# Two halo tokens of a gated convolution: four 32-column tiles of plain fp32 on the raw weights

## The chip, the cores and the metric

The kernel runs on all 8 cores of one Trainium2 chip (two dies of four cores). The metric is the device time of the slowest core, in microseconds (us). Each core works alone on its own 128 of the 1024 tokens; the cores exchange nothing.

## The reference, cut to what matters

A decoder block: RMS norm, one wide projection, a short gated convolution beside sliding-window attention, a merge by gates, and a SwiGLU feed-forward. The part that the change touches is the convolution's input. The convolution has three taps, so the first tokens of a core need the product `cc * cx` of the two tokens before its own. These two are called the halo.

```python
h = rms_norm(x, g_mix[l])
proj = jnp.einsum('bsd,dn->bsn', h, w_in[l])
cb, cc, cx, q, k, v, gate_c, gate_a = jnp.split(proj, SPLIT_POINTS, axis=-1)
conv_y = cb * causal_depthwise_conv(cc * cx, conv_w[l])   # CONV_K = 3
...
merged = jax.nn.sigmoid(gate_c) * conv_out + jax.nn.sigmoid(gate_a) * attn_out
x = x + jnp.einsum('bsd,de->bse', merged, w_o[l])
```

## The kernel before, in words

All weights come from memory once, as a stream of 36 chunks (`STREAM`, 2 MB each, the last smaller) in the order in which they are used: kv, cc0, cx0, q0, q1, cc1, cx1, cb0, cb1, the gates, the output projections, then the feed-forward (g, u and d chunks). cc and cx have two chunks of 512 output columns each, so the halo is needed in four chunks: cc0, cx0, cc1, cx1.

A chunk goes through four hands. SyncE issues two loads of 1 MB into one of six slots `w_raw` (`load_weights`, L278; it waits until TensorE has finished the chunk six places earlier). ScalarE rounds it into `w_hi` (`split_high`, L667; three slots). VectorE computes `w_lo = w_raw - w_hi` (`split_low`, L918), and `w_lo` lies in the same memory as `w_raw`: the raw chunk is overwritten half by half. TensorE multiplies (`k8`, L380, and `k4`, L400) in fp32r, three products for each of the 8 feature tiles: `a_hi*w_hi`, `a_lo*w_hi`, `a_hi*w_lo`. That is 24 matmuls of 128x512 a chunk. A half of a chunk is four feature tiles, 12 matmuls; `between` is work put between the halves.

The halo before: ScalarE lays two columns of hi and two of lo for each feature tile into `halo`, the other 124 of 128 columns being zero. After its own 24 matmuls each of the four chunks gets 16 more (8 tiles by `w_hi`, 8 by `w_lo`) into the bank `halo_out`. ScalarE scales four rows of it into `halo_c` (`leave_halo`, L654 by `copy`), TensorE turns those by eight transposes (`turn_halo`, L540), and VectorE adds hi and lo rows and multiplies cc by cx (`gate_halo`, L994 to L998). Its result is wanted only by `add_taps`.

Around it lies attention, on all engines in fixed orders. TensorE: `score(g)` (L504), `turn_probs(g)` (L438) in the middle of a later chunk, `weigh_values(g)` (L524). VectorE: `softmax_start(g)` (L1005 to L1013), `softmax_end(g)` (L1018 to L1023, frees `turn_probs(g)`), `mask_probs(g)`, `gate_u`, `add_taps` (L1040). ScalarE: a copy of the scores (L765), the exponentials (L772), and copies out of PSUM (L654). Every engine works through its own list in order, so one that waits holds up all that is behind it. VectorE's list before, from the middle of the attention's start on:

```python
split_after("cx0")      # q1 second half, cc1 first half
gate_halo(0)
split_after("q0")       # cc1 second half, cx1 first half
split_low(AT["cx1"], 4, 8)
softmax_start(0)
split_low(AT["cb0"], 0, 4)
softmax_end(0)
```

Then follow start 1, two halves of weights, end 1, mask 0, `gate_u(1)`, start 2, two halves, `gate_halo(1)`, end 2, mask 1, `add_taps(0)`, start 3, two halves, end 3.

Of the kernel before, what the change touches and what calls it, by code (L numbers as in the profile page):

```python
# [23 lines left out]
P = 128  # L24
# [14 lines left out]
HALO_TOKENS = TAPS - 1  # L39
HALO_ROWS = 2 * HALO_TOKENS  # L40
ROT = HEAD // 4
# [11 lines left out]
for _p in range(1, PAIRS - 1):  # L53
# [31 lines left out]
FIRST_TABLE = {"ident": P, "gains": 2 * KT}  # L85
TABLE = {"keep_cur": P, "take_cur": P, "halo_rows": P, "prev_bias": 1, "rope_cos": 2 * ROT,
         "rope_sin": 2 * ROT, "conv_w": TAPS * KT, "sinks": N_HEADS}


def columns(tensor, widths):  # L90
    at = 0
    for width in widths.values():
        yield tensor[:, at:at + width]
        at += width


def block_kernel(nc, x_own_d, xt_own_d, xt_prev_d, w_stream, g_final_d, first_table_d, table_d, out_d):
    with ExitStack() as ctx:
        def sb(name, shape, dt=F32):
            return ctx.enter_context(nc.sbuf_tensor(name, shape, dt))  # L100

        def sem(name):
            return ctx.enter_context(nc.semaphore(name))
# [37 lines left out]
        squares = sb("squares", [P, KT, P])  # L141
        halo = nc.alloc_sbuf_tensor_at("halo", [P, KT, P], F32R, offset=at)
        tanh_c = sb("tanh_c", [P, D])
        merged = tanh_c
        x_gain = tanh_c
        halo_c = tanh_c[0:HALO_ROWS, :].rearrange("p (w n) -> p w n", w=2)
        branch = pt_cur[0][:].rearrange("p t q -> p (t q)")
# [10 lines left out]
        ident, gain = columns(first_table, FIRST_TABLE)  # L158
        keep_cur, take_f, halo_rows, prev_bias, rope_cos, rope_sin, taps, sink = columns(table, TABLE)
        rope_cos, rope_sin = (t.rearrange("p (w r) -> p w r", w=2) for t in (rope_cos, rope_sin))  # L160
# [8 lines left out]
        rstd_halo = sb("rstd_halo", [P, 1])  # L169
        halo_lo, halo_sum = (sb(n, [P, KT, HALO_TOKENS]) for n in ("halo_lo", "halo_sum"))  # L170
        row_max, top, neg_max = (sb(n, [P, N_HEADS]) for n in ("row_max", "top", "neg_max"))
# [20 lines left out]
        gained = sem("gained")  # L192
        halo_ready = sem("halo_ready")
        ones_ready, first_squared, square_sums, mean_ready = (sem(n) for n in (
# [13 lines left out]
        u_ready, halo_read = sem("u_ready"), sem("halo_read")  # L208
        halo_turned, halo_half, halo_u = sem("halo_turned"), sem("halo_half"), sem("halo_u")
        u_t_ready, tap_step, y_ready = sem("u_t_ready"), sem("tap_step"), sem("y_ready")  # L210
# [7 lines left out]

        halo_ps = sum_ps[:, N:N + 8 * HALO_ROWS].rearrange("p (k r) -> p k r", r=HALO_ROWS)

        halo_out = [wide_ps[:, N:2 * N], sum_ps[:, N:2 * N], sum_ps[:, 0:N], sum_ps[:, N:2 * N]]

# [126 lines left out]
        def _(pe):  # L349

            OWN = ((a_hi, 0, 0), (a_lo, 1, 0), (a_hi, 0, 1))
            PREV = ((b_hi, 0, 0), (b_hi, 0, 1), (b_lo, 1, 0))
            HALO = ((halo, 0, 0), (halo, 0, 1))
            CONV = ((b_hi, 0, 0), (b_lo, 1, 0), (b_hi, 0, 1))
# [95 lines left out]
            def own_bank(name):  # L450
                return proj(name), OWN, ()

            def halo_bank(n, *waits):
                return halo_out[n], HALO, waits

            def own_k8(name, **how):
                k8(name, [own_bank(name)], **how)
# [10 lines left out]

            k8("cc0", [own_bank("cc0"), halo_bank(0, (halo_ready, 2))], between=sum_squares)

# [16 lines left out]

            k8("cx0", [own_bank("cx0"), halo_bank(1, (kv_read, 4))], between=turn_keys)

# [20 lines left out]
            def turn_probs(g, free):  # L510
                pe.wait_ge(probs_scaled, g + 1)
                pe.wait_ge(*free)
                turn(f"p{g}", [scores[g % 2][:, t, :] for t in range(GROUP)])
# [21 lines left out]
            def turn_halo(half):  # L535

                pe.wait_ge(halo_read, 2 * half + 2)
                for w in range(2):
                    for j in range(4):
                        last = nc.tensor.transpose(halo_ps[:, w * 4 + j, :], halo_c[:, w, j * P:(j + 1) * P],  # L540
                                                   ident[0:HALO_ROWS, 0:HALO_ROWS])
                last.then_inc(halo_turned, 1)
# [4 lines left out]
            pe.wait_ge(u_ready, 1)  # L547
            own_k8("q1")
            turn_queries(0)
            pe.wait_ge(q_read, 1)  # L550
            k8("cc1", [own_bank("cc1"), halo_bank(2)], between=lambda: score(0))
            turn_queries(1)
            score(1)
            pe.wait_ge(q_read, 2)
            k8("cx1", [own_bank("cx1"), halo_bank(3, (halo_u, 1))], between=lambda: turn_probs(0, (q_t_ready, 1)))
            score(2)
# [95 lines left out]
        def _(act):  # L652
# [26 lines left out]
            def split_prev(half):  # L679

                act.wait_ge(warmed_up, 1)
                act.wait_ge(gained, half + 3)
                copy(tiles(b_hi, half), tiles(hp_g, half), split_hi)
# [10 lines left out]
            split_prev(0)  # L694
            split_prev(1)
            square_first(1, hp_f)

            act.wait_ge(setup_done, 3)
            act.wait_ge(split_hi, SPLIT["prev1"])
            copy(halo[:, :, 0:HALO_TOKENS], b_hi[:, :, P - HALO_TOKENS:P].bitcast(F32), halo_ready)  # L700
            split_high(1, 0, 4)
            act.wait_ge(split_lo, SPLIT["prev1"])
            copy(halo[:, :, HALO_TOKENS:HALO_ROWS], b_lo[:, :, P - HALO_TOKENS:P].bitcast(F32), halo_ready)
            split_high(1, 4)
            act.wait_ge(mean_ready, 1)
# [35 lines left out]

            def leave_halo(which):
                if which >= 2:

                    act.wait_ge(halo_turned, 1)
                copy(halo_c[:, which % 2, :], halo_out[which][0:HALO_ROWS, :], halo_read, rstd_halo[0:HALO_ROWS, :])

# [162 lines left out]
        def _(dve):  # L910
            V = nc.vector

            def split_low(i, first, end):

                part = eighths_of(i, first, end)
                dve.wait_ge(w_hi_ready, split_count(i, end))
                hi, raw, lo = w_hi[i % HI_SLOTS][:, part], w_raw[i % RAW_SLOTS][:, part], w_lo[i % RAW_SLOTS][:, part]
                V.tensor_tensor(lo, raw, hi.bitcast(F32), ALU.subtract).then_inc(w_lo_ready, end - first)  # L918
# [24 lines left out]
            V.memset(b_hi[:, 0:4, :].bitcast(F32), 0.0).then_inc(setup_done, 1)  # L943
            V.memset(halo[:].bitcast(F32), 0.0).then_inc(setup_done, 1)
            dve.wait_ge(first_table_loaded, 16)
# [43 lines left out]
            def gate_halo(half):  # L989

                dve.wait_ge(halo_turned, half + 1)
                if half:
                    dve.wait_ge(halo_u, 1)
                V.tensor_copy(halo_lo[:], halo_ps[:, :, HALO_TOKENS:]).then_inc(halo_half, 1)  # L994
                dve.wait_ge(halo_half, 2 * half + 1)
                V.tensor_tensor(halo_sum[:], halo_ps[:, :, 0:HALO_TOKENS], halo_lo[:], ALU.add).then_inc(halo_half, 1)
                dve.wait_ge(halo_half, 2 * half + 2)
                V.tensor_tensor(u_t[:, 4 * half:4 * half + 4, 0:HALO_TOKENS], halo_sum[:, 0:4, :], halo_sum[:, 4:8, :],  # L998
                                ALU.mult).then_inc(halo_u, 1)
# [46 lines left out]
            gate_u(0)  # L1046
            split_after("cx0")
            gate_halo(0)
            split_after("q0")
            split_low(AT["cx1"], 4, 8)  # L1050
            softmax_start(0)
            split_low(AT["cb0"], 0, 4)
# [155 lines left out]
def shape_constants():  # L1208

    f32 = np.float32  # L1210
    j = np.arange(P)
    inv_freq = f32(500000.0) ** (-np.arange(0, ROT, 2, dtype=f32) / f32(ROT))
    angle = np.arange(-P, S, dtype=f32)[:, None] * inv_freq[None, :].astype(f32)
    cos, sin = np.cos(angle).astype(f32), np.sin(angle).astype(f32)
    cos, sin = np.concatenate([cos, cos], 1), np.concatenate([-sin, sin], 1)
    halo_rows = np.zeros((P, P), f32)
    halo_rows[P - HALO_TOKENS + j % HALO_TOKENS, j] = 1.0
    shared = {"ident": np.eye(P, dtype=f32), "keep_cur": (j[:, None] <= j[None, :]).astype(f32),
              "take_cur": (j[None, :] <= j[:, None]).astype(f32), "halo_rows": halo_rows}
    per_core = []  # L1220
    for c in range(CORES):
        both = lambda t: np.ascontiguousarray(np.stack([t[c * P:(c + 1) * P], t[(c + 1) * P:(c + 2) * P]], 1))
        per_core.append({**shared, "rope_cos": both(cos), "rope_sin": both(sin),
                         "prev_bias": np.full((P, 1), NEG if c == 0 else 0.0, f32)})
    return per_core
# [84 lines left out]
```

## Time and profile before

| | us |
|---|---|
| median of 3 runs | 256.83 (256.80 to 257.03) |
| the profiled execution's own time | 257.59 |
| its span on the slowest core (core 0) | 255.8 |
| spans of the eight cores | 254.3 to 255.8 |
| granted TensorE clock, mean by core | 0.993 to 0.999 |
| TensorE matmul busy | 247.3 (97%) |
| VectorE busy | 211.7 (83%) |
| ScalarE busy | 184.4 (72%) |
| share of the end-to-end chain on TensorE | 88% |

PE is TensorE's matmul side, PEld its weight loads, DVE VectorE, ACT ScalarE, POOL GpSimd, SP SyncE. L380 is line 380 of the program. A plain fp32 matmul stands in the trace as two records, an fp32r matmul as one. The duration of a single record includes the way through the array, so rates are read from starts and from sums of many. "Idle before" is an engine's idle time ahead of an instruction, with what ended it.

### The profile page before, as it was taken

Reading aid. Unit: us, or ns where it says so; the run is one execution under the profiler, and the core shown is the slowest. Engines: PE = TensorE matmul, PEld = TensorE weight load, DVE = VectorE, ACT = ScalarE, POOL = GpSimd, SP = SyncE. Lnnn points to the kernel's source line nnn. Section 1 sums busy time; section 2 is a strip of 40 time slices with the busy share of each in tenths; the row PEclk is TensorE's granted clock in tenths of the full one; section 3 lists DMA queues with packets and bytes.
Section 4 is the critical chain, followed back from the end, with each engine's and each line's share of the span. In section 5 each row is a group of like instructions: output and inputs, shape, how many; then the busy total and the mean of one; then the engine's idle time right before and its main releaser. Section 6 shows DMA issues by size and latency. Waiting matters only on the chain.

```text
span 255.8 us, 3094 instructions; the slowest of 8 cores (254.3 to 255.8 us)
## 1 busy us (share of the span) xinstructions
PE 247.3 (97%) x1142; PEld 197.4 (77%) x1142; DVE 211.7 (83%) x196; ACT 184.4 (72%) x201; POOL 14.6 (6%) x28
## 2 busy tenths in 40 slices
PE   7989999999999999999999999999999999999990
PEld 6758888787787777778888877888888888887880
DVE  4395499687596999997899988999999959759774
ACT  4538595789877989667976693997967585486913
POOL 0226410041000000000000000000000000000000
PEclk9999999999999999999999999999999999999999
DMA  7999999999999999999999999999999999999102
GB/s 138 285 337 329 322 337 324 352 324 340 322 328 340 318 341 324 328 341 296 300 322 345 337 338 342 329 343 327 338 333 350 327 331 329 331 336 310 61 0 82
DMA packets 12974, 77.59 MB, mean 303 GB/s; under 512 B 1440, under 2 KB 1696, under 8 KB 4256
## 3 DMA queue, kind: packets, MB, share of 16 engines
q1 hardware_dynamic: 12672, 77.06, 91.9%
q10 hardware_dynamic: 288, 0.34, 0.4%
q8 instruction: 9, 0.15, 0.2%
q14 instruction: 5, 0.04, 0.1%
HBM read 76.87 MB, written 0.52 MB: 303 GB/s over the span
## 4 chain that ended last, share of the span: by engine, by line
PE 88%; DVE 5%; DMA 3%; ACT 2%; issue 1%; SPq 0%; DVEq 0%
PE proj_ps L380 45%; PE sum_ps L400 11%; PE wide_ps L380 11%; PE sum_ps L380 8%; PE wide_ps L400 4%; PE turn_ps L438 4%; DMA h_f<-in_xt_own 3%; DVE w_lo L918 3%; PE wide_ps L504 2%; PE sum_ps L524 2%; ACT w_hi L667 1%; DVE x L1187 1%; PE sum_ps L540 0%; ACT cb L686 0%; DVE a_lo L930 0%
## 5 line engine op out<-in xcount | busy, mean ns | idle before, releaser
L918 DVE TENSOR_TENSOR w_lo<-w_raw,w_hi 128x2048 fp32r<-128x2048 f32 (+2 forms) x82 | 162.7, 2022 | 18.4 <-ACT w_hi L667 18.3
L667 ACT ACTIVATE w_hi<-w_raw 128x2048 fp32r<-128x2048 f32 (+1 forms) x80 | 134.0, 1719 | 16.2 <-DMA w_raw<-in_w_stream 12.1
L380 PE MATMUL proj_ps<-w_hi,a_hi 128*128 128x512 f32 x160 | 44.9, 402 | 0.0
L380 PE MATMUL proj_ps<-w_hi,a_lo 128*128 128x512 f32 x160 | 43.1, 391 | 0.0
L380 PE MATMUL proj_ps<-w_lo,a_hi 128*128 128x512 f32 x160 | 42.9, 390 | 0.0
L380 PEld LDWEIGHTS proj_ps<-w_hi,a_lo 128*128 128x128 f32 x160 | 29.9, 188 | 6.7 <-DVE a_lo L930 0.2
L380 PEld LDWEIGHTS proj_ps<-w_lo,a_hi 128*128 128x128 f32 x160 | 30.0, 188 | 6.5 <-DVE w_lo L918 0.2
L380 PEld LDWEIGHTS proj_ps<-w_hi,a_hi 128*128 128x128 f32 x160 | 28.6, 188 | 6.1 <-issue 1.0
L400 PE MATMUL sum_ps<-w_hi,b_hi 128*128 128x512 f32 x44 | 17.2, 391 | 0.0
L400 PE MATMUL sum_ps<-w_hi,b_lo 128*128 128x512 f32 x44 | 17.1, 389 | 0.0
L400 PE MATMUL sum_ps<-w_lo,b_hi 128*128 128x512 f32 x44 | 12.2, 389 | 0.0
L447 PE MATMUL sum_ps<-b_hi 128*128 128x512 f32 x34 | 10.0, 463 | 1.5 <-DVE b_hi L943 1.5
L380 PE MATMUL wide_ps<-w_hi,a_hi 128*128 128x512 f32 x40 | 11.0, 397 | 0.0
L380 PE MATMUL wide_ps<-w_hi,a_lo 128*128 128x512 f32 x40 | 10.7, 390 | 0.0
L380 PE MATMUL wide_ps<-w_lo,a_hi 128*128 128x512 f32 x40 | 10.7, 389 | 0.0
L447 PEld LDWEIGHTS sum_ps<-b_hi 128*128 128x128 f32 x34 | 7.8, 233 | 3.3 <-DVE b_hi L943 1.5
L400 PEld LDWEIGHTS sum_ps<-w_lo,b_hi 128*128 128x128 f32 x44 | 8.3, 188 | 1.7
L400 PEld LDWEIGHTS sum_ps<-w_hi,b_lo 128*128 128x128 f32 x44 | 8.3, 188 | 1.7
L400 PEld LDWEIGHTS sum_ps<-w_hi,b_hi 128*128 128x128 f32 x44 | 8.3, 188 | 1.7
L654 ACT ACTIVATE b_hi<-turn_ps 128x512 fp32r<-128x512 f32 (+1 forms) x8 | 4.5, 566 | 6.8 <-PE turn_ps L438 6.8
L380 PEld LDWEIGHTS wide_ps<-w_hi,a_lo 128*128 128x128 f32 x40 | 7.5, 188 | 1.6
L380 PEld LDWEIGHTS wide_ps<-w_lo,a_hi 128*128 128x128 f32 x40 | 7.5, 188 | 1.6
(162 smaller groups left out, 280.5 us busy)
## 6 DMA issues: line engine op xcount, KB each, us to landing
w_raw<-in_w_stream SPq DMA_DIRECT2D x68, 1024.0 KB, 18.0
w_raw<-in_w_stream SPq DMA_DIRECT2D x12, 256.0 KB, 8.7
h_f<-in_xt_own SPq DMA_DIRECT2D x2, 256.0 KB, 4.9
hp_f<-in_xt_prev SPq DMA_DIRECT2D x2, 256.0 KB, 8.4
x<-in_x_own SPq DMA_DIRECT2D x1, 512.0 KB, 24.9
u_t<-in_g_final SPq DMA_DIRECT2D x1, 512.0 KB, 12.3
out_tokens<-x SPq DMA_DIRECT2D x1, 256.0 KB, 2.3
out_tokens<-x ACTq DMA_DIRECT2D x1, 256.0 KB, 2.6
```

The source lines that it names most:

```text
L380: last = nc.tensor.matmul(out, st[:, k, :], weights[meets_low][:, cols(k)], start=(k == 0 and j == 0), stop=(k == KT - 1 and j == len(pass ...
L400: return nc.tensor.matmul(ps[:, cols(n)], st[:, base + k, :], w[:, at:at + N], start=first, stop=final)
L438: last = nc.tensor.transpose(bank[:, j, :], src, ident)
L447: last = nc.tensor.matmul(sum_ps[:, 0:N], b_hi[:, 0, :], b_hi[:, 0:4, :], start=True, stop=True)
L504: last = nc.tensor.matmul(wide_ps[:, slot * 2 * P:(slot + 1) * 2 * P], q_t[rows, 2 * g + j, :], k_t[rows, g // 2, :, :].rearrange("p a k - ...
L524: last = nc.tensor.matmul(sum_ps[odd * HEAD:(odd + 1) * HEAD, 2 * g * P:2 * (g + 1) * P], v[:, own, kv_head * HEAD:(kv_head + 1) * HEAD], ...
L654: return nc.scalar.activation(dst, src, ACT.Copy, scale=scale).then_inc(done, 1)
L667: nc.scalar.activation(w_hi[i % HI_SLOTS][:, part], w_raw[i % RAW_SLOTS][:, part], ACT.Copy).then_inc(w_hi_ready, step)
L918: V.tensor_tensor(lo, raw, hi.bitcast(F32), ALU.subtract).then_inc(w_lo_ready, end - first)
L1187: V.tensor_tensor(x[:, cols(n)], sum_ps[:, cols(n)], x[:, cols(n)], ALU.add).then_inc(x3_ready, 1)
```

## The change

The halo's products are made from the raw weights in plain fp32. `halo` holds 32 columns (two of them tokens, 30 zero) for each of the 8 feature tiles. The four feature tiles of a half chunk go side by side into four 32-column tiles of the array, which write the four groups of 32 output partitions; the second half adds to the first. A chunk takes 8 such matmuls. What `turn_halo` did with a transpose it now does with a product by `halo_pick`, a 128x2 matrix that sums the four groups. VectorE's `gate_halo` loses its addition.

The order changes too. The halo of cc0 comes ahead of cc0's own products, that of cx0 half in the middle of cc0 and half behind it, that of cc1 in the middle of q1, that of cx1 half in the middle of cc1 and half behind it. Since the raw weights are overwritten by `split_low`, `split_low` of these four chunks now waits for `halo_done`, and VectorE's list has `softmax_start(0)` ahead of `split_low(cx1, 4, 8)`.

```diff
@@ TensorE
-            def halo_bank(n, *waits):
-                return halo_out[n], HALO, waits
+            def halo_half(name, half):
+                i = AT[name]
+                pe.wait_ge(*part_loaded(i, half))
+                for j in range(4):
+                    rows = slice(HALO_COLS * j, HALO_COLS * (j + 1))
+                    k = 4 * half + j
+                    last = nc.tensor.matmul(halo_out[HALO_OF.index(name)][rows, :], halo[:, k, :],
+                                            w_raw[i % RAW_SLOTS][:, cols(k)], start=(half == 0), stop=(half == 1))
+                last.then_inc(halo_done, 1)
...
-            k8("cc0", [own_bank("cc0"), halo_bank(0, (halo_ready, 2))], between=sum_squares)
+            pe.wait_ge(halo_ready, 1)
+            halo_half("cc0", 0)
+            halo_half("cc0", 1)
+            def squares_and_halo():
+                sum_squares()
+                halo_half("cx0", 0)
+            own_k8("cc0", between=squares_and_halo)
+            halo_half("cx0", 1)
...
-            k8("cx0", [own_bank("cx0"), halo_bank(1, (kv_read, 4))], between=turn_keys)
+            own_k8("cx0", between=turn_keys)
...
                 pe.wait_ge(halo_read, 2 * half + 2)
+                if half == 0:
+                    pe.wait_ge(kv_read, 4)
                 for w in range(2):
                     for j in range(4):
-                        last = nc.tensor.transpose(halo_ps[:, w * 4 + j, :], halo_c[:, w, j * P:(j + 1) * P],
-                                                   ident[0:HALO_ROWS, 0:HALO_ROWS])
+                        last = nc.tensor.matmul(halo_ps[:, w * 4 + j, :], halo_c[:, w, j * P:(j + 1) * P], halo_pick,
+                                                start=True, stop=True)
...
-            own_k8("q1")
+            def halo_cc1():
+                pe.wait_ge(kv_read, 4)
+                halo_half("cc1", 0)
+                halo_half("cc1", 1)
+            own_k8("q1", between=halo_cc1)
+            pe.wait_ge(halo_read, 2)
             turn_queries(0)
             pe.wait_ge(q_read, 1)
-            k8("cc1", [own_bank("cc1"), halo_bank(2)], between=lambda: score(0))
+            def score_and_halo():
+                score(0)
+                pe.wait_ge(halo_u, 1)
+                halo_half("cx1", 0)
+            own_k8("cc1", between=score_and_halo)
+            halo_half("cx1", 1)
             turn_queries(1)
             score(1)
             pe.wait_ge(q_read, 2)
-            k8("cx1", [own_bank("cx1"), halo_bank(3, (halo_u, 1))], between=lambda: turn_probs(0, (q_t_ready, 1)))
+            own_k8("cx1", between=lambda: turn_probs(0, (q_t_ready, 1)))
@@ ScalarE
             split_prev(0)
             split_prev(1)
+            act.wait_ge(setup_done, 3)
+            copy(halo[:, :, 0:HALO_TOKENS], hp_g[:, :, P - HALO_TOKENS:P], halo_ready)
             square_first(1, hp_f)
-            act.wait_ge(setup_done, 3)
-            act.wait_ge(split_hi, SPLIT["prev1"])
-            copy(halo[:, :, 0:HALO_TOKENS], b_hi[:, :, P - HALO_TOKENS:P].bitcast(F32), halo_ready)
-            split_high(1, 0, 4)
-            act.wait_ge(split_lo, SPLIT["prev1"])
-            copy(halo[:, :, HALO_TOKENS:HALO_ROWS], b_lo[:, :, P - HALO_TOKENS:P].bitcast(F32), halo_ready)
-            split_high(1, 4)
+            split_high(1)
...
             def leave_halo(which):
+                act.wait_ge(halo_done, 2 * which + 2)
                 if which >= 2:
                     act.wait_ge(halo_turned, 1)
-                copy(halo_c[:, which % 2, :], halo_out[which][0:HALO_ROWS, :], halo_read, rstd_halo[0:HALO_ROWS, :])
+                copy(halo_c[:, which % 2, :], halo_out[which], halo_read, rstd_halo[:])
@@ VectorE
             def split_low(i, first, end):
                 part = eighths_of(i, first, end)
+                if STREAM[i] in HALO_OF:
+                    dve.wait_ge(halo_done, 2 * HALO_OF.index(STREAM[i]) + (1 if end <= EIGHTHS // 2 else 2))
                 dve.wait_ge(w_hi_ready, split_count(i, end))
...
-                V.tensor_copy(halo_lo[:], halo_ps[:, :, HALO_TOKENS:]).then_inc(halo_half, 1)
-                dve.wait_ge(halo_half, 2 * half + 1)
-                V.tensor_tensor(halo_sum[:], halo_ps[:, :, 0:HALO_TOKENS], halo_lo[:], ALU.add).then_inc(halo_half, 1)
-                dve.wait_ge(halo_half, 2 * half + 2)
-                V.tensor_tensor(u_t[:, 4 * half:4 * half + 4, 0:HALO_TOKENS], halo_sum[:, 0:4, :], halo_sum[:, 4:8, :],
+                V.tensor_copy(halo_cx[:], halo_ps[:, 4:8, :]).then_inc(halo_cx_ready, 1)
+                dve.wait_ge(halo_cx_ready, half + 1)
+                V.tensor_tensor(u_t[:, 4 * half:4 * half + 4, 0:HALO_TOKENS], halo_ps[:, 0:4, :], halo_cx[:],
                                 ALU.mult).then_inc(halo_u, 1)
...
             gate_u(0)
-            split_after("cx0")
+            split_low(AT["q1"], 4, 8)
             gate_halo(0)
-            split_after("q0")
+            split_low(AT["cc1"], 0, 4)
+            split_low(AT["cc1"], 4, 8)
+            split_low(AT["cx1"], 0, 4)
+            softmax_start(0)
             split_low(AT["cx1"], 4, 8)
-            softmax_start(0)
             split_low(AT["cb0"], 0, 4)
             softmax_end(0)
```

## Rows read from the trace of the kernel before

**Rows 1.** The page: its head, and busy time by engine.
```profile
span 255.8 us, 3094 instructions; the slowest of 8 cores (254.3 to 255.8 us)
...
PE 247.3 (97%) x1142; PEld 197.4 (77%) x1142; DVE 211.7 (83%) x196; ACT 184.4 (72%) x201; POOL 14.6 (6%) x28
```
**Rows 2.** Busy by stretch: PE, PEld, DVE, ACT, POOL, then clock, DMA share, GB/s.
```profile
112.00:130.00 18.00, 18.00 (x81) 14.90 (x80) 15.26 (x10) 14.88 (x13) 0.00 (x0) 1.00 0.99 313
...
150.00:235.00 85.00, 84.65 (x384) 69.09 (x384) 75.33 (x49) 62.20 (x45) 0.00 (x0) 1.00 1.00 334
```
**Rows 3.** The chain of work: start us, us, what; its part before 112 us.
```profile
24.51 2.72 PE proj_ps L380 x12
27.23 0.34 PE wide_ps L465 x4
27.57 2.89 PE proj_ps L380 x12
30.46 3.73 PE wide_ps L380 x16
34.19 0.12 PE wide_ps L473 x2
34.30 2.84 PE proj_ps L380 x12
37.14 0.44 PE turn_ps L438 x4
...
46.80 0.58 PE sum_ps L540 x8
...
58.97 1.06 PE wide_ps L504 x8
60.03 2.94 PE proj_ps L380 x12
...
87.48 1.01 PE sum_ps L524 x8
88.50 2.96 PE proj_ps L380 x12
...
99.02 0.44 PE turn_ps L438 x4
```
**Rows 4.** Timeline of PE, records under way in two short windows of `weigh_values(0)`.
```profile
87.89 0.39 PE L524 MATMUL sum_ps<-pt_cur,v 128*64 128x256 f32 x2
...
88.11 0.39 PE L524 MATMUL sum_ps<-pt_cur,v 128*64 128x256 f32 x2
```
**Rows 5.** Timeline of PEld at 27.23 us: two successive loads of plain fp32.
```profile
27.07 0.19 PEld L465 LDWEIGHTS wide_ps<-ones,cb 128*128 128x128 f32 x1
27.18 0.19 PEld L465 LDWEIGHTS wide_ps<-ones,u_t 128*128 128x128 f32 x1
```
**Rows 6.** Timeline of DVE: start us, us, engine, line, operation, count, idle before.
```profile
58.90 2.29 DVE L918 TENSOR_TENSOR w_lo<-w_raw,w_hi 128x2048 fp32r<-128x2048 f32 x1 [1.44 <-ACT w_hi L667]
61.20 0.74 DVE L1005 COPY_PREDICATED scores<-take_cur,wide_ps 128x512 f32<-128x512 uint8 x1
...
63.05 2.28 DVE L918 TENSOR_TENSOR w_lo<-w_raw,w_hi 128x2048 fp32r<-128x2048 f32 x1
...
88.29 2.31 DVE L1040 SCALAR_TENSOR_TENSOR h_f<-u_t,table,h_f 128x128 f32<-128x128 f32 x8
...
97.31 0.69 DVE L1023 TENSOR_TENSOR scores<-scores,inv_denom 128x512 f32<-128x512 f32 x1
97.92 0.69 DVE L1031 TENSOR_TENSOR pt_cur<-pt_all,table 128x512 f32<-128x512 f32 x1
```
**Rows 7.** Timeline of ACT near the end: splits of weights and the loads they await.
```profile
219.62 1.92 ACT L667 ACTIVATE w_hi<-w_raw 128x2048 fp32r<-128x2048 f32 x1 [1.00 <-DMA w_raw<-in_w_stream]
...
229.50 1.92 ACT L667 ACTIVATE w_hi<-w_raw 128x2048 fp32r<-128x2048 f32 x1 [0.35 <-DMA w_raw<-in_w_stream]
```
**Rows 8.** Timeline of PE in the last `gu` chunk: the turn of act4.
```profile
232.67 0.66 PE L438 MATMUL turn_ps<-first_table,act_pair 128*128 128x128 f32 x4 [0.17 <-DVE act_pair L1167]
```

More of the change, by code:

```diff
@@ L39 @@
 HALO_TOKENS = TAPS - 1
-HALO_ROWS = 2 * HALO_TOKENS
+HALO_COLS = 32
 ROT = HEAD // 4
@@ L85 @@
 FIRST_TABLE = {"ident": P, "gains": 2 * KT}
-TABLE = {"keep_cur": P, "take_cur": P, "halo_rows": P, "prev_bias": 1, "rope_cos": 2 * ROT,
+TABLE = {"keep_cur": P, "take_cur": P, "halo_rows": P, "halo_pick": HALO_TOKENS, "prev_bias": 1, "rope_cos": 2 * ROT,
          "rope_sin": 2 * ROT, "conv_w": TAPS * KT, "sinks": N_HEADS}
@@ L141, in block_kernel @@
         squares = sb("squares", [P, KT, P])
-        halo = nc.alloc_sbuf_tensor_at("halo", [P, KT, P], F32R, offset=at)
+        halo = nc.alloc_sbuf_tensor_at("halo", [P, KT, HALO_COLS], F32, offset=at)
         tanh_c = sb("tanh_c", [P, D])
@@ L145, in block_kernel @@
         x_gain = tanh_c
-        halo_c = tanh_c[0:HALO_ROWS, :].rearrange("p (w n) -> p w n", w=2)
+        halo_c = tanh_c[:].rearrange("p (w n) -> p w n", w=2)
         branch = pt_cur[0][:].rearrange("p t q -> p (t q)")
@@ L158, in block_kernel @@
         ident, gain = columns(first_table, FIRST_TABLE)
-        keep_cur, take_f, halo_rows, prev_bias, rope_cos, rope_sin, taps, sink = columns(table, TABLE)
+        keep_cur, take_f, halo_rows, halo_pick, prev_bias, rope_cos, rope_sin, taps, sink = columns(table, TABLE)
         rope_cos, rope_sin = (t.rearrange("p (w r) -> p w r", w=2) for t in (rope_cos, rope_sin))
@@ L169, in block_kernel @@
         rstd_halo = sb("rstd_halo", [P, 1])
-        halo_lo, halo_sum = (sb(n, [P, KT, HALO_TOKENS]) for n in ("halo_lo", "halo_sum"))
+        halo_cx = sb("halo_cx", [P, 4, HALO_TOKENS])
         row_max, top, neg_max = (sb(n, [P, N_HEADS]) for n in ("row_max", "top", "neg_max"))
@@ L192, in block_kernel @@
         gained = sem("gained")
-        halo_ready = sem("halo_ready")
+        halo_ready, halo_done = sem("halo_ready"), sem("halo_done")
         ones_ready, first_squared, square_sums, mean_ready = (sem(n) for n in (
@@ L208, in block_kernel @@
         u_ready, halo_read = sem("u_ready"), sem("halo_read")
-        halo_turned, halo_half, halo_u = sem("halo_turned"), sem("halo_half"), sem("halo_u")
+        halo_turned, halo_cx_ready, halo_u = sem("halo_turned"), sem("halo_cx_ready"), sem("halo_u")
         u_t_ready, tap_step, y_ready = sem("u_t_ready"), sem("tap_step"), sem("y_ready")
@@ L217, in block_kernel @@
         kv_ps = {1: sum_ps[:, 0:N], 0: sum_ps[:, N:2 * N]}
-        halo_ps = sum_ps[:, N:N + 8 * HALO_ROWS].rearrange("p (k r) -> p k r", r=HALO_ROWS)
-        halo_out = [wide_ps[:, N:2 * N], sum_ps[:, N:2 * N], sum_ps[:, 0:N], sum_ps[:, N:2 * N]]
+        halo_ps = sum_ps[:, N:N + 8 * HALO_TOKENS].rearrange("p (k r) -> p k r", r=HALO_TOKENS)
+        halo_out = [wide_ps[:, N:2 * N], turn_ps[1][:].rearrange("p k t -> p (k t)"), sum_ps[:, 0:N], sum_ps[:, N:2 * N]]
+        HALO_OF = ["cc0", "cx0", "cc1", "cx1"]
         def proj(name):
@@ L352, in _ @@
             PREV = ((b_hi, 0, 0), (b_hi, 0, 1), (b_lo, 1, 0))
-            HALO = ((halo, 0, 0), (halo, 0, 1))
             CONV = ((b_hi, 0, 0), (b_lo, 1, 0), (b_hi, 0, 1))
@@ L943, in _ @@
             V.memset(b_hi[:, 0:4, :].bitcast(F32), 0.0).then_inc(setup_done, 1)
-            V.memset(halo[:].bitcast(F32), 0.0).then_inc(setup_done, 1)
+            V.memset(halo[:], 0.0).then_inc(setup_done, 1)
             dve.wait_ge(first_table_loaded, 16)
@@ L1217, in shape_constants @@
     halo_rows[P - HALO_TOKENS + j % HALO_TOKENS, j] = 1.0
-    shared = {"ident": np.eye(P, dtype=f32), "keep_cur": (j[:, None] <= j[None, :]).astype(f32),
+    halo_pick = np.zeros((P, HALO_TOKENS), f32)
+    for t in range(HALO_TOKENS):
+        halo_pick[t::HALO_COLS, t] = 1.0
+    shared = {"halo_pick": halo_pick, "ident": np.eye(P, dtype=f32), "keep_cur": (j[:, None] <= j[None, :]).astype(f32),
               "take_cur": (j[None, :] <= j[:, None]).astype(f32), "halo_rows": halo_rows}
```

## The prediction

> **What bounds the kernel now.** I read the page first: PE is busy 97% of the span, VectorE 83%, ScalarE 72% [rows 1]. Then the busy times by stretch: the DMA share is 0.99 to 1.00 from 112 us on to 235 us and the rate 313 to 334 GB/s [rows 2]. So two things are full at once, PE and the stream of weights, and a shorter PE can only help as far as the loads allow. Then the chain of waits in order of time: before 112 us it lies on PE without a hole, so there every saved PE microsecond counts until something else is late [rows 3]. What could be late is VectorE, because the change makes it wait for the halo: its timeline between 58 and 98 us is the third view [rows 6]. Last the end, where ScalarE waits for loads [rows 7].
>
> **Halo matmuls removed.** 16 fp32r matmuls a chunk take 3.73 us; four chunks, 14.9 us [rows 3].
>
> **Halo matmuls added.** A chunk has 8 plain fp32 matmuls of 512 columns, two records each. The trace has no four-tile matmul. The nearest is `weigh_values`: plain fp32, 256 columns, two 64-column tiles. There two records start together and the next two 0.22 us (87.89 to 88.11) later [rows 4]; 8 records take 1.01 us [rows 3]. So a record moves 256 columns in 0.215 us, and two tiles run side by side. At 512 columns a record takes 0.43 us. Bounds for a half chunk (8 records): four tiles at once 2 x 0.43 = 0.86; two at once, as the row shows, 1.72; none, 3.44. I take 0.86, since two tiles in the row lose nothing against one another; the others are rivals. Entering the tiles costs 1.01 - 4 x 0.215 = 0.15, and the 12 fp32r matmuls that follow take 2.96 in place of 2.72 [rows 3], 0.24 more. There are six visits: cc0 both halves, cx0 twice, cc1 both halves, cx1 twice. Sum: 8 halves x 0.86 = 6.9, entries 6 x 0.15 = 0.9, the slower group behind it 3 x 0.24 = 0.7 (behind the others a small group had caused it already, or a small group follows): 8.5 us. Saved: 14.9 - 8.5 = 6.4 us.
>
> The Trainium skill (TensorEngine Tiling (Array Packing), Key Properties) says that changing the tiling mode drains TensorE; the 0.15 and 0.24 of the rows are what I see of it. The same skill (TensorE: Matmul & The Clock Gate, Part 3) gives 2.38 times for three column tiles, not 3: an estimate by that page is a half chunk of 0.86 x 3/2.38 = 1.08 us. It speaks against this change and would land where the second rival does; the two tiles of [rows 4] do not show such a loss.
>
> **Turning the halo.** Before, 8 transposes take 0.58 us [rows 3]. Now 8 plain matmuls are 16 records, each with a full 128-column load; two such loads start 0.11 us apart [rows 5]. So 16 x 0.11 + 0.15 = 1.9 us, 1.3 more, twice: 2.6 us. Bounds: 0.6 (no dearer than the transposes) and 3.6 (0.22 a record, as in rows 4). It stands in the middle of q0 and of cb0, with no cover on PE. Net on PE: 6.4 - 2.6 = 3.8 us saved, if nobody is late.
>
> **When the pieces come.** I add up PE from the end of kv, 24.51, by [rows 3]: cc0's halo 1.87, its first half 2.72 + 0.24, squares 0.34, cx0's halo half 1.01, second half 2.96, halo 1.01, L473 0.12; cx0 2.84 + 0.44 + 2.75 ends at 40.8. It began at 34.8 against 34.3 before: nothing is gained here yet, as the halo of cx0 is paid ahead. q0 with the turn 2.75 + 1.9 + 2.95: 48.4. q1 with cc1's halo 2.72 + 1.87 + 2.95: 55.9. The turn of queries 0.44, cc1's first half 2.75, score 1.06, cx1's halo half 1.01: 61.2, and with its end some 0.2 later VectorE is released at 61.4. The second half of cc1 and the last halo half free the other `split_low(cx1)` at 65.3.
>
> **VectorE's new wait.** Behind `split_low(cx1, 0, 4)` the whole list of VectorE stands: before, it began its last part at 58.90 with only the second half of cx1 to do [rows 6]. Now at 61.4 both halves are open. Durations are those of [rows 6]: a half of weights 2.25, a softmax start 1.85 (61.20 to 63.05), a softmax end 1.0 (0.31 of small operations and 0.69), a mask 0.6, `gate_u` 0.75, taps 2.35, `gate_halo` 0.35 with one operation less. From the release on to the end of `softmax_end(3)`: 9 halves 20.25, four starts 7.4, four ends 4.0, two masks 1.2, `gate_u` 0.75, `gate_halo` 0.35, taps 2.35: 36.3 us without a hole, so 97.7. Before, `softmax_end(3)` ended at 97.92 [rows 6] though VectorE had begun earlier, since it held some 4.8 us of holes. These holes now hide most of the wait. ScalarE's exponentials fit between (its list is at most as late as VectorE's).
>
> Two turns on PE wait for this. `turn_probs(0)`, in the middle of cx1: PE arrives at 65.15 + 0.44 + 1.06 + 2.96 = 69.6, `softmax_end(0)` ends at 61.4 + 2.25 + 1.85 + 2.25 + 2.25 + 1.0 = 71.0: 1.4 us lost. `turn_probs(3)`, in the middle of gc0: from 71.1, groups of 25.4 us in all follow (the same groups as before, with the turn of the halo at 1.9 and no halo matmuls), so PE arrives at 96.5; VectorE frees it at 97.7: 1.2 us lost. It then starts at 97.7 in place of the 98.9 before (99.02 in the chain is its first end) [rows 3]. The gain there is 1.2 us: of 3.8 us, 1.4 and 1.2 go back into waits for VectorE.
>
> **Behind it.** After 98 us VectorE is 0.2 us ahead of before at most, but the weights for the gates are ready some 5 us ahead of PE, so the 1.2 us stay. At the end the loads can stop it: loads end at 219.6 and 229.5 with two others between [rows 7], so the second half of `gu5` lands near 226.2; 1.92 for its high part, 2.29 for its low part [rows 6, 7], 0.69 for the product: act4 can be turned at 231.1 at the earliest, 1.5 us before the 232.67 of now [rows 8]. The forecast of 1.2 us passes under this cap. Moved along without price: ScalarE's copies of the halo (as long for 128 rows as for 4, hidden), the earlier `halo` copy, SyncE's loads (they wait for the end of a chunk's own products, which comes earlier).
>
> **The sum.** Profiled execution 257.6 - 1.2 = 256.4; it stood 0.8 above the median of 256.83, so the median becomes 255.6.
>
> **Rivals.** (1) More is kept. The entries cost nothing and cx1's halo comes 1.2 us earlier (five visits ahead of it at 0.24 less): VectorE ends at 96.5, and the cap at the end decides. It gives 1.5 us, or up to 2.6 if earlier issues win back the 18 x (1 - 313/334) = 1.1 us in which the stream ran below its rate [rows 2]: 254.2 to 255.3, say 254.7. Against it: the 0.15 and 0.24 are in the rows.
>
> (2) The four tiles hinder one another in part. Between the bounds of 0.86 (all four at once) and 1.72 (two at once) I take a quarter of the way: a half chunk takes 1.08; seven halves lie ahead of VectorE's release, so it comes 7 x 0.22 = 1.5 us later, and VectorE frees `turn_probs(3)` at 99.2, 0.3 us after the start of before: 257.2. This is the side of slower, with one mechanism: the release at L918 by `halo_done`. It decides from a release at 62.6 (61.4 + 1.2); each microsecond beyond is lost one for one. The same holds if the turn of the halo or a wait for a load ahead of it is longer than I say; a further 1 us gives 258.2.
>
> (3) Only two tiles run at once, as in [rows 4], because each tile streams its own weights and the row shows no more than two such streams. A half takes 1.72, the release comes 7 x 0.86 = 6.0 us later, VectorE's end at 103.7, the loss 4.8 us: 261.6. In its favour: nothing in the trace shows four. Against: two show no loss at all.
>
> (4) The tiles don't run side by side: a half takes 3.44, the release is 18 us later and the loss 17 us: 274. [rows 4] speaks against it.
>
> **How the numbers follow.** Forecast 255.6 (254.9 to 256.4): 0.45. Rival 1, 254.7: 0.12. Rival 2 with its longer form, 256.5 to 258.5: 0.25. Rival 3, 261.6: 0.13. Rival 4: 0.05. The range goes from 254.2 to 258.8 and leaves rivals 3 and 4 out, 0.18. A measurement can tell about 0.2%, 0.5 us, from no change: faster is below 256.3, slower above 257.3. Faster: 0.12 and nine tenths of the 0.45, 0.52. Same: the rest of it and 0.07 of rival 2, 0.12. Slower: 0.18 and 0.18: 0.36.
>
> **What would show it.** Four records of the new matmuls that start within some ns and the next four 0.43 us later; 1.87 us for cc0's visit; 1.9 us for the turn of the halo; VectorE idle twice before its low parts of cc1 and cx1, the second time until about 61.4; PE waiting for VectorE ahead of `turn_probs(0)` and `turn_probs(3)`. It is wrong if VectorE has no hole before 61 us, if PE has no wait in the middle of cx1 and gc0, or if PE waits for raw weights in the halo's visits.

## The result and the profile after

The changed kernel takes 255.54 us (255.45 to 255.66, 4 runs) against 256.93 us (256.80 to 257.44, 4 runs) for the one before: a ratio of 0.9945, 95% interval 0.9933 to 0.9957. It is 1.4 us faster; 255.6 had been forecast. The ratios and intervals here and below are of those runs alone in which neither group of four cores was slowed against the other.

The profiled execution of the changed kernel is 255.45 us, its span 253.7 us on core 7. Head of its page and busy time by engine, the counterpart of [rows 1]:

```profile
span 253.7 us, 3127 instructions; the slowest of 8 cores (252.2 to 253.7 us)
...
PE 242.8 (96%) x1158; PEld 188.6 (74%) x1158; DVE 209.4 (83%) x194; ACT 183.6 (72%) x200; POOL 11.8 (5%) x28
```

TensorE's busy time fell by 4.5 us between these two cores; core by core it fell by 3.3 to 4.7 us, 3.8 in the median. The time fell by 1.4. The chain of the changed kernel (start us, us, what), to be laid beside [rows 3]; kv ends here at 23.40, 1.1 us earlier on this core's clock than in the rows of before (24.51), so I add 1.1 us where times of the two are compared:

```profile
23.40 1.85 PE wide_ps L460 x16
25.26 2.99 PE proj_ps L380 x12
28.25 0.34 PE wide_ps L473 x4
28.58 0.99 PE turn_ps L460 x8
29.58 2.94 PE proj_ps L380 x12
32.52 1.00 PE turn_ps L460 x8
...
42.76 1.68 PE sum_ps L560 x16
44.44 5.55 PE proj_ps L380 x24
50.00 1.85 PE sum_ps L460 x16
51.85 2.99 PE proj_ps L380 x12
...
55.61 4.60 issue
60.21 2.29 DVE w_lo L951
```

L460 is the new halo matmul, L560 the new turn. A chunk's halo costs 1.85 us where [rows 3] had 3.73, and the 12 matmuls behind it 2.94 to 2.99 where 2.72 had stood. Two short windows of TensorE's timeline show how the records of cc0 run (records under way, start, length, count):

```profile
23.34 0.64 PE L460 MATMUL wide_ps<-w_raw,halo 128*32 128x512 f32 x4
```

```profile
24.22 0.61 PE L460 MATMUL wide_ps<-w_raw,halo 128*32 128x512 f32 x4
```

Four records start together (the four span 0.64 us, where one alone lasts 0.59 to 0.62), and 0.88 us later, two rounds on, again four: 0.44 us a round, all four tiles at once. Nothing in [rows 4] had shown more than two.

At 55.61 the chain leaves TensorE: it goes on through VectorE, which is idle until 60.21. The profile calls this idle time "issue" and names no releaser. That it is the halo of cx1 follows from the code and from TensorE's timeline, where its first half ends at 60.08:

```profile
59.02 1.06 PE L460 MATMUL sum_ps<-w_raw,halo 128*32 128x512 f32 x8
```

VectorE's timeline around that place, the counterpart of [rows 6] (its `split_low` is L951 here):

```profile
51.12 4.49 DVE L951 TENSOR_TENSOR w_lo<-w_raw,w_hi 128x2048 fp32r<-128x2048 f32 x2 [3.25 <-PE sum_ps L460]
60.21 2.29 DVE L951 TENSOR_TENSOR w_lo<-w_raw,w_hi 128x2048 fp32r<-128x2048 f32 x1 [4.60 <-issue]
62.42 0.72 DVE L1036 COPY_PREDICATED scores<-take_cur,wide_ps 128x512 f32<-128x512 uint8 x1
...
69.05 0.69 DVE L1054 TENSOR_TENSOR scores<-scores,inv_denom 128x512 f32<-128x512 f32 x1
...
95.29 0.69 DVE L1054 TENSOR_TENSOR scores<-scores,inv_denom 128x512 f32<-128x512 f32 x1
95.90 0.68 DVE L1062 TENSOR_TENSOR pt_cur<-pt_all,table 128x512 f32<-128x512 f32 x1
```

VectorE stands idle for 3.25 and then 4.60 us, starts at 60.21 and has no hole to speak of until `softmax_end(3)` is done; the operation behind it starts at 95.90, 35.7 us later. On TensorE both turns of probabilities that were named now wait for it:

```profile
69.80 0.44 PE L438 MATMUL turn_ps<-first_table,scores 128*128 128x128 f32 x2 [1.13 <-DVE scores L1054]
...
96.04 0.66 PE L438 MATMUL turn_ps<-first_table,scores 128*128 128x128 f32 x4 [0.91 <-DVE scores L1054]
```

The turn at 96.04 is the 98.86 of before, which on core 0 reads:

```profile
98.86 0.27 PE L438 MATMUL turn_ps<-first_table,scores 128*128 128x128 f32 x1
```

Shifted by 1.1 us, the turn of now stands at 97.1, a gain of 1.7 us. The start of a core scatters by as much as the change is worth: over the eight cores kv ends between 23.1 and 24.5 us before and between 22.6 and 24.0 us after. So the surest figure is counted from the end of kv. From there to the turn of act4 near the end [rows 8] each of the eight cores takes 208.2 us before and 206.5 to 206.6 us after: 1.6 us less on every one.

The end, ScalarE's timeline in the changed kernel, for [rows 7]:

```profile
214.77 1.92 ACT L700 ACTIVATE w_hi<-w_raw 128x2048 fp32r<-128x2048 f32 x1 [1.14 <-DMA w_raw<-in_w_stream]
221.66 0.69 ACT L903 ACTIVATE silu_pair<-proj_ps,rstd 128x512 f32<-128x512 f32 x1 [4.97 <-PE proj_ps L380]
222.25 0.59 ACT L687 ACTIVATE b_hi<-turn_ps 128x512 fp32r<-128x512 f32 x1
222.73 5.53 ACT L700 ACTIVATE w_hi<-w_raw 128x2048 fp32r<-128x2048 f32 x3
```

Before the last `gu` chunk ScalarE waits 4.97 us for TensorE, and then splits three halves one behind the other without waiting for a load: the stream is ahead here. This was so before the change too. Core 7 of before shows the same stretch, and so do five more of the eight cores; core 0, whose rows [rows 7] has, waits for a load only with the third half:

```profile
223.00 0.69 ACT L873 ACTIVATE silu_pair<-proj_ps,rstd 128x512 f32<-128x512 f32 x1 [3.87 <-PE proj_ps L380]
...
224.07 5.52 ACT L667 ACTIVATE w_hi<-w_raw 128x2048 fp32r<-128x2048 f32 x3
```

On the cores of [rows 7] and of this timeline, the way from this `silu_pair` to the turn of act4 takes 8.30 us in both kernels (224.37 to 232.67, 221.66 to 229.96), so the gain of TensorE passes in full. The stream itself was a little quicker: in 110 to 230 us the eight cores had 330 to 335 GB/s before and 335 to 341 after; in 60 to 110 us they overlap (330 to 336 and 330 to 337).

### The profile page after: what moved, and what is told of

Read it like the earlier page. It is cut to its first block, busy times and chain, and to the rows that moved or that the text cites. A ratio compares the mean times of both kernels' runs of the same rounds, so it can differ in the third digit from the quotient of the medians.

```text
span 253.7 us, 3127 instructions; the slowest of 8 cores (252.2 to 253.7 us)
## 1 busy us (share of the span) xinstructions
PE 242.8 (96%) x1158; PEld 188.6 (74%) x1158; DVE 209.4 (83%) x194; ACT 183.6 (72%) x200; POOL 11.8 (5%) x28
## 4 chain that ended last, share of the span: by engine, by line
PE 72%; DVE 17%; issue 5%; ACT 2%; DMA 2%; SPq 0%; DVEq 0%; ACTq 0%
PE proj_ps L380 36%; PE sum_ps L400 11%; PE wide_ps L380 10%; DVE w_lo L951 10%; PE wide_ps L400 4%; PE sum_ps L380 4%; PE turn_ps L438 3%; DMA h_f<-in_xt_own 2%; DVE row_max L1038 1%; DVE scores L1036 1%; ACT w_hi L700 1%; PE sum_ps L541 1%; PE turn_ps L460 1%; DVE h_f L1071 1%; PE sum_ps L460 1%
## 5 line engine op out<-in xcount | busy, mean ns | idle before, releaser
L951 DVE TENSOR_TENSOR w_lo<-w_raw,w_hi 128x2048 fp32r<-128x2048 f32 (+2 forms) x82 | 162.2, 2018 | 21.9 <-ACT w_hi L700 9.4
L447 PE MATMUL sum_ps<-b_hi 128*128 128x512 f32 x34 | 9.4, 440 | 1.5 <-DVE b_hi L976 1.5
L963 DVE TENSOR_TENSOR b_lo<-turn_ps,b_hi 128x512 fp32r<-128x512 f32 (+1 forms) x8 | 5.2, 653 | 6.1 <-ACT b_hi L687 6.0
L802 ACT ACTIVATE scores<-scores,neg_max 128x128 f32<-128x128 f32 x16 | 6.2, 392 | 4.3 <-DVE sink_arg L1044 4.3
```

The source lines that it names most:

```text
L447: last = nc.tensor.matmul(sum_ps[:, 0:N], b_hi[:, 0, :], b_hi[:, 0:4, :], start=True, stop=True)
L802: nc.scalar.activation(scores[g % 2][:, t, :], scores[g % 2][:, t, :], ACT.Exp, bias=neg_max[:, at], scale=SCALE, accum_out=exp_sum[:, at] ...
L963: V.tensor_tensor(dst, whole, hi.bitcast(F32), ALU.subtract).then_inc(split_lo, 1)
```

## The experiments

All four were timed in one job, which fell on a chip that grants TensorE less: the kernel before has a mean clock of 0.90 there and a median of 276.52 us (275.57 to 279.09, 17 runs). On it cores 0 to 3 had a lower clock than cores 4 to 7 in most runs. Beside the device time I therefore give the median span of cores 4 to 7, over all runs: 271.6 us for the kernel before (clock 0.908). The changed kernel was not timed on this chip. So what follows is set against the kernel before; the forecasts below are turned into such differences by the 256.9 and 255.5 us of the two kernels at the full clock.

The clock differs between the versions too, and with it the time. Within one kernel, a core whose mean clock is 0.01 lower takes 1.7 us (before) to 2.1 us (e2) longer, by a straight line through the spans of all its cores and runs. The column "at 0.90" is an estimate: each kernel's line is read at a clock of 0.90, where the kernel before stands at 273.1 us, and its difference is given. Cores 4 to 7 alone give the same within 0.2 us.

| | what is altered | device time, us | cores 4 to 7, us (clock) | less before | at 0.90 | forecast of theory 1 |
|---|---|---|---|---|---|---|
| before | | 276.52 | 271.6 (0.908) | | | |
| e1 | cx1's halo ahead of cc1 | 275.82 | 268.2 (0.911) | -3.4 | -3.0 | -3.4 |
| e2 | two tiles of 64 columns | 282.08 | 276.1 (0.914) | +4.5 | +6.2 | +4.6 |
| e3 | the turn done twice | 282.88 | 276.6 (0.892) | +5.0 | +1.9 | +0.3 |
| e4 | first softmax start back | 278.73 | 271.9 (0.904) | +0.3 | -0.2 | +0.3 |

**e1: the halo of cx1 ahead of cc1.**

```diff
             def score_and_halo():
                 score(0)
-                pe.wait_ge(halo_u, 1)
-                halo_half("cx1", 0)
+            pe.wait_ge(halo_u, 1)
+            halo_half("cx1", 0)
+            halo_half("cx1", 1)
             own_k8("cc1", between=score_and_halo)
-            halo_half("cx1", 1)
...
+            split_low(AT["cx1"], 4, 8)
             softmax_start(0)
-            split_low(AT["cx1"], 4, 8)
```

> Both halo halves of cx1 come ahead of cc1's own products, so VectorE is freed for both halves of cx1 at once, and VectorE's list goes back to the order of before (second half of cx1 ahead of the first softmax start). The same work on every engine as in the changed kernel. Theory 1 (the missing 2.6 us of the 3.8 went into TensorE's two waits for VectorE, which start with VectorE idle until 60.2 us for the halo of cx1): the idle stretch of 4.6 us ends some 4 us earlier, softmax_end(0) is done 2.7 us earlier, both waits of TensorE (1.1 and 0.9 us in the changed kernel's trace) go, and the time falls by 2.0 us, 255.5 to 253.5. Theory 2 (the stream of weights at the end is what holds the changed kernel): the waits go as well but the time falls by less than 0.5 us, 255.0 to 255.5. Theory 3 (the waits are harmless): no change.

The device time is 275.82 us (274.37 to 277.27, 8 runs) against 276.52, without an interval. On cores 4 to 7 it is 3.4 us below the kernel before, at one clock about 3.0. VectorE's timeline on core 3, the slowest:

```profile
54.44 4.49 DVE L951 TENSOR_TENSOR w_lo<-w_raw,w_hi 128x2048 fp32r<-128x2048 f32 x2 [5.28 <-PE sum_ps L460]
60.27 4.92 DVE L951 TENSOR_TENSOR w_lo<-w_raw,w_hi 128x2048 fp32r<-128x2048 f32 x2 [1.33 <-issue]
65.78 0.74 DVE L1036 COPY_PREDICATED scores<-take_cur,wide_ps 128x512 f32<-128x512 uint8 x1 [0.60 <-ACT scores L795]
```

and TensorE's chain there:

```profile
59.15 1.85 PE sum_ps L460 x16
...
69.45 2.95 PE proj_ps L380 x12
72.40 0.44 PE turn_ps L438 x4
```

The idle stretch of 4.60 us has become 1.33, and `turn_probs(0)` follows the products of cx1 without a gap. That first wait is gone on all eight cores, so it comes from where the halo of cx1 lies. The second, ahead of `turn_probs(3)`, is gone only on cores 2 and 3, whose clock in 60 to 110 us was 0.92. Cores 4 and 5 (0.97 and 0.98) keep 0.60 and 0.64 us, and cores 0, 1, 6 and 7 (0.99 to 1.00) keep 1.11 to 1.14 us. Core 7:

```profile
96.28 0.66 PE L438 MATMUL turn_ps<-first_table,scores 128*128 128x128 f32 x4 [1.13 <-DVE scores L1054]
```

So half of the expectation was missed: where TensorE runs at nearly the full clock, its waits fall from 2.0 to 1.1 us and not to nothing. VectorE's list was started earlier, but it has new holes, in which it waits for ScalarE's copy of the scores (0.64 and 0.53 us on core 7) and its exponentials (0.38 us), and takes 38.3 us there (57.84 to 96.15) where the changed kernel's took 35.7. The time at one clock, -3.0 us against the kernel before, lies nearer to theory 1 (-3.4) than to theory 2 (-1.9 to -1.4) and theory 3 (-1.4). Set against a wait of 0.9 us less, it does not confirm the 2.0 us forecast over the changed kernel, and that comparison at the full clock was not tried.

**e2: two tiles of 64 columns.**

```diff
-HALO_COLS = 32
+HALO_COLS = 64
...
-                    rows = slice(HALO_COLS * j, HALO_COLS * (j + 1))
+                    rows = slice(HALO_COLS * (j % 2), HALO_COLS * (j % 2 + 1))
...
-                                            w_raw[i % RAW_SLOTS][:, cols(k)], start=(half == 0), stop=(half == 1))
+                                            w_raw[i % RAW_SLOTS][:, cols(k)], start=(half == 0 and j < 2), stop=(half == 1 and j > 1))
```

> The halo's matmuls use two 64-column tiles instead of four 32-column tiles; the number of matmuls stays. Theory 1: a half chunk takes 1.72 in place of 0.86 us, seven halves lie ahead of VectorE's release, which comes 6.0 us later (66.2), and the time rises by 6.0 us to 261.5, as VectorE bounds both. Were TensorE alone the bound, it would be the eight halves less the 2 us of waits: 4.9 us, 260.4. If four tiles had not run at once anyway, nothing would change: 255.5.

282.08 us (281.20 to 283.17, 5 runs), a ratio of 1.0182 to the kernel before (1.0144 to 1.0220). Its chain on core 2, a half chunk at 68.58 and a whole one at 23.43 and 56.94:

```profile
23.43 4.36 PE wide_ps L460 x16
...
56.94 4.36 PE sum_ps L460 x16
...
67.51 1.06 PE wide_ps L521 x8
68.58 1.87 PE sum_ps L460 x8
```

The half at 68.58 takes 1.87 us, 1.72 and 0.15 as forecast; the whole ones take 4.36, in stretches where the granted clock was 0.86 (20 to 30 us) and 0.81 (50 to 60 us), against 0.97 and 1.00 from 60 to 80 us. VectorE's second idle stretch has grown from 4.60 to 6.75 us, and its `split_low(cx1, 0, 4)` starts at 70.55:

```profile
70.55 2.29 DVE L951 TENSOR_TENSOR w_lo<-w_raw,w_hi 128x2048 fp32r<-128x2048 f32 x1 [6.75 <-issue]
```

The time came out 4.5 us above the kernel before at a somewhat higher clock and 6.2 us at one clock, so that the +4.6 of the forecast was met in the first reading only by the clock. Either way it is slower than the kernel before: the change pays only because all four tiles run at once.

**e3: the turn done twice.**

```diff
-                for w in range(2):
+                for w in (0, 1, 0, 1):
```

> The eight matmuls that turn the halo are done twice over, in both places (the second pass writes the same numbers). Each place gets 16 records of 0.105 us more, 1.7 us. Theory 1: only the first place (in q0) lies ahead of VectorE's release; the second (in cb0) fills the wait before turn_probs(3), of which there is 0.9 us and then 1.7 more. So the time rises by 1.7 us, to 257.2. Theory 3 (TensorE bounds all through): 3.4 us, to 258.9.

282.88 us (281.18 to 285.14, 8 runs), a ratio of 1.0194 (1.0151 to 1.0237). This misses both forecasts. The chain on core 3:

```profile
45.43 4.14 PE sum_ps L560 x32
...
78.03 0.75 PE turn_ps L438 x4
...
86.42 3.47 PE sum_ps L560 x32
```

The second turn, at 3.47 us for 32 records, costs what was forecast (twice 1.7); the first, 4.14, is dearer by 0.7 at a granted clock of 0.81. What differs besides is the clock of the whole: 0.892 on cores 4 to 7, the lowest of the four, against 0.908 before. At one clock the difference is +1.9 us, so some 3 of the 5 us go with the clock. Why it was lower with this kernel was not tried.

The +1.9 is still 1.6 above theory 1 and close to theory 3 (+2.0). The waits tell more. On all eight cores TensorE no longer waits ahead of `turn_probs(3)`, and ahead of `turn_probs(0)` it still waits, 0.36 to 0.99 us. On core 3:

```profile
78.03 0.75 PE L438 MATMUL turn_ps<-first_table,scores 128*128 128x128 f32 x4 [0.36 <-DVE scores L1054]
```

So TensorE does not bound all through, as theory 3 has it; theory 1 fits the waits, but its sum was wrong. The first place delays TensorE and VectorE alike, so the wait ahead of `turn_probs(3)` doesn't grow by 1.7; the second place fills its 0.9 us, and 0.8 is left to pay. That makes 2.5 us and not 1.7, +1.1 against the kernel before. The last 0.8 us of the +1.9 are not explained, and e3 decides between the theories by its waits, not by its time.

**e4: the first softmax start back behind the second half of cx1.**

```diff
-            softmax_start(0)
             split_low(AT["cx1"], 4, 8)
+            softmax_start(0)
```

> Only VectorE's order goes back: the second half of cx1 ahead of the first softmax start, the rest as in the changed kernel. VectorE then waits with the first softmax start until the last halo half of cx1 is done behind cc1, about 64.1 us, and score(1) waits for that start. Theory 1: softmax_end(0) is done near 71.4 in place of 69.7 and the time rises by 1.7 us, to 257.2. Theory 3 (harmless waits): no change, 255.5.

278.73 us (277.34 to 288.50, 12 runs), a ratio of 1.0069 to the kernel before (1.0036 to 1.0102). TensorE's timeline on core 2:

```profile
72.81 1.14 PE L521 MATMUL wide_ps<-silu_pair,hp_f 64*128 64x256 f32 x8 [2.61 <-DVE scores L1036]
```

`score(1)` waits 2.61 us for VectorE's first operation of the softmax start, on all eight cores. This wait exists neither in the changed kernel nor in e1. With VectorE's old order the kernel was no faster than before on this chip, so the reordering of its list seems to belong to the change; the changed kernel itself, which would show it, was not timed there. The time, +0.3 us on cores 4 to 7 and -0.2 at one clock, is nearer to theory 1 (+0.3) than to harmless waits (theory 3, -1.4).

## Why the prediction was right

**Four tiles at once.** A half chunk was put at 0.86 us and 0.15 for the entry; it measured 0.99 and 1.00, a whole chunk 1.85 for 1.87. Rival 3, two at once, was what e2 was made to be: 1.87 us a half, and a kernel 4.5 us slower than before. Rival 4 is ruled out by the four records that start together. Rival 2, by which the tiles hinder one another, would have shown 1.23 us for a half with its entry; it did not. An estimate by the Trainium skill (TensorE: Matmul & The Clock Gate, Part 3: 2.38 times for three column tiles) was 1.08 us for a half, and the entry; the trace disagrees with it, 0.99 with the entry. The drain at a change of tiling mode (the Trainium skill, TensorEngine Tiling (Array Packing), Key Properties) can be no more than the entry and the slower group behind, 0.14 and 0.22 to 0.27 us.

**The turn.** 1.9 us was forecast, 1.68 is in the chain: the 0.15 for an entry was one addition too many, since 16 loads of 0.105 us are 1.68.

**VectorE's release and its list.** Forecast at 61.4 with kv ending at 24.51; measured 60.21 with kv ending at 23.40, thus 61.3. The list behind it was put at 36.3 us without a hole and took 35.7. The waits of 1.4 and 1.2 us on TensorE were 1.13 and 0.91.

**The sum.** The 3.8 us of matmul work saved and the 2.6 us lost again gave 1.2. In the traces, 3.7 us were saved up to `turn_probs(3)` (the gain of 1.7 there and the waits of 2.0), and 2.0 were lost, so the term that was too large is the waits. At the turn of act4 1.6 us are left on each of the eight cores. That the medians differ by 1.4, and that 255.6 met 255.54, is in part luck: the device time also holds what lies ahead of the end of kv, and there the cores of one trace are 1.3 to 1.4 us apart.

**The end.** A cap of 1.5 us was put at the last `gu` chunk, on the premise that loads land when they did. This step was not right: there ScalarE waited for TensorE and not for a load, and on most cores it did so before the change as well, which [rows 7], cut from core 0, did not show. The 1.6 us gained at the turn of act4 already pass the cap. It did no harm to the forecast, because that lay below it. Where the loads do set a limit at the full clock stays open; e1's gain was measured at a lower clock, where the stream has more time.

## What to carry to other kernels

Ask of every operation that is moved what else it now frees or holds: here the halo matmuls became the gate for VectorE's whole list, and more than half of what they saved (2.0 of 3.7 us) was handed back through two waits that none of them touches. An engine that has idle stretches takes in a late start up to their length, so add up its list from the moment of release, and look where its last product is wanted. Work that frees others is worth trying ahead of the long products and not between them. In e1 this took away the first wait everywhere, but VectorE, started earlier, then waited for ScalarE, and the second wait stayed on six of the eight cores.

## What the runs showed that I had not expected

The granted clock differs between chips. On the first chip every core of both kernels shows 1.00 from 60 to 230 us. On the second, all cores of the four versions show 0.84 to 0.87 of 2.4 GHz from 110 to 230 us, and 0.88 to 1.00 from 60 to 110 us. The busy time by stretch of e4 on core 2 (us: PE, PEld, DVE, ACT, POOL, then clock, DMA share, GB/s):

```profile
60.00:110.00 50.00, 45.92 (x253) 33.20 (x252) 42.33 (x63) 42.47 (x77) 1.51 (x4) 1.00 0.88 292
110.00:230.00 120.00, 119.93 (x489) 98.40 (x488) 101.07 (x73) 81.92 (x60) 0.00 (x0) 0.85 0.98 325
```

and of e1 on core 3, where the waits are gone:

```profile
60.00:110.00 50.00, 50.00 (x256) 37.76 (x249) 46.90 (x68) 43.24 (x75) 2.95 (x3) 0.92 0.98 318
110.00:230.00 120.00, 119.93 (x486) 98.32 (x485) 99.29 (x68) 82.44 (x61) 0.00 (x0) 0.84 0.99 322
```

These two rows look as if a wait that is removed were paid back by a slower clock. Other cores of the same two runs don't bear it out: e1's core 7 waits less than e4's core 5 and has the higher clock.

```profile
60.00:110.00 50.00, 48.87 (x262) 36.83 (x261) 47.28 (x71) 43.56 (x77) 0.61 (x1) 0.99 1.00 333
```

```profile
60.00:110.00 50.00, 47.39 (x247) 34.65 (x246) 45.16 (x67) 41.16 (x74) 0.00 (x0) 0.93 0.94 309
```

What is left is the measured difference itself. e1's device time, which the slowest core sets, is only 0.7 us below the kernel before (275.82 and 276.52), while its cores 4 to 7 are 3.4 us below: its cores 2 and 3 had a clock of 0.88 in the median, against 0.89 to 0.90 before. Why they did is open.
